# A dilated-attention and convolution encoder layer: values of two head pairs in one matmul, and a new order at three seams

**Trace summary.** How to read it: one execution, slowest core, us unless ns; L and a number is a source line. 1 busy time by engine, 2 the same in 40 slices (tenths; PEclk the granted TensorE clock), 3 DMA queues, 4 the chain that set the end, 5 groups by cost and what they waited for, 6 DMA issues and landing times.

```text
span 1554.0 us, 28999 instructions; the slowest of 8 cores (1552.1 to 1554.0 us)
## 1 busy us (share of the span) xinstructions
PE 1499.5 (96%) x11719; PEld 849.6 (55%) x11872; DVE 941.9 (61%) x1440; ACT 702.3 (45%) x1166; POOL 143.0 (9%) x286
## 2 busy tenths in 40 slices
PE   4999999999999999999999999999899999999996
PEld 2445445576576665566765567666344444444442
DVE  4677777335957657667477584685944444445444
ACT  4455454355655545655456454565422222222222
POOL 4121123000000000000000000001100000000001
PEclk9999999999999999999999999999999999999999
DMA  9755555322420321413215123153943333243224
GB/s 211 174 114 101 121 99 97 62 50 38 87 36 17 68 57 41 78 15 67 53 28 98 22 44 69 26 91 56 182 110 80 99 93 109 82 109 101 70 74 149
DMA packets 63014, 127.40 MB, mean 82 GB/s; under 512 B 8224, under 2 KB 29856, under 8 KB 62880
## 3 DMA queue, kind: packets, MB, share of 16 engines
q1 hardware_dynamic: 44544, 91.98, 22.4%
q0 software_dynamic: 18336, 33.56, 15.4%
HBM read 127.03 MB, written 32.05 MB: 102 GB/s over the span
## 4 chain that ended last, share of the span: by engine, by line
PE 87%; DVE 8%; ACT 2%; issue 2%; DMA 1%; SPq 0%; POOL 0%; POOLq 0%; DVEq 0%; ACTq 0%
PE ps L391 51%; PE ps L671 12%; PE ps L991 7%; PE ps L1017 6%; PE ps L774 6%; PE ps L737 3%; DVE X L810 3%; PE ps L436 1%; DMA X<-xw 1%; DVE X L748 1%; ACT X L381 1%; DVE X L789 1%; DVE X L831 1%; DVE X L384 1%; ACT X L744 1%
## 5 line engine op out<-in xcount | busy, mean ns | idle before, releaser
L391 PE MATMUL ps<-hnT,wbf 128*128 128x512 bf16 (+1 forms) x2903 | 652.3, 375 | 11.4 <-issue 2.8
L391 PEld LDWEIGHTS ps<-hnT,wbf 128*128 128x128 bf16 x3008 | 281.8, 98 | 318.1 <-issue 12.3
L381 ACT ACTIVATE X<-ps 128x512 bf16<-128x512 f32 (+2 forms) x320 | 219.2, 694 | 211.1 <-PE ps L391 209.0
L748 DVE TENSOR_TENSOR X<-X,et 128x512 bf16<-128x512 bf16 x384 | 159.6, 423 | 208.0 <-ACT X L744 198.4
L744 ACT ACTIVATE X<-ps 128x512 bf16<-128x512 f32 x384 | 208.0, 597 | 149.8 <-PE ps L737 143.7
L391 PE MATMUL ps<-hnT,X 128*128 128x512 bf16 (+1 forms) x1126 | 243.3, 367 | 1.7 <-DVE X L820 0.3
L671 PE MATMUL ps<-wbf,hnT 128*128 128x128 bf16 x3744 | 231.1, 222 | 0.0
L671 PEld LDWEIGHTS ps<-wbf,hnT 128*128 128x128 bf16 x3744 | 223.9, 123 | 1.0
L996 DVE SCALAR_TENSOR_TENSOR hnT<-hnT,ps 128x512 f32<-128x512 f32 x128 | 87.5, 686 | 150.8 <-PE ps L991 150.8
L391 PEld LDWEIGHTS ps<-hnT,X 128*128 128x128 bf16 x1152 | 107.8, 98 | 126.2 <-DVE X L820 0.8
L892 ACT ACTIVATE hnT<-ps,cf 128x512 f32<-128x512 f32 x128 | 87.4, 683 | 144.4 <-PE ps L391 144.3
(11 more groups left out here) (48 smaller groups left out, 875.6 us busy)
## 6 DMA issues: line engine op xcount, KB each, us to landing
X<-xw SPq DMA_DIRECT2D x80, 512.0 KB, 6.1
wbf<-w_in POOLq DMA_DIRECT2D x95, 256.0 KB, 6.0
y<-X SPq DMA_DIRECT2D x32, 512.0 KB, 3.8
X<-w_in POOLq DMA_DIRECT2D x17, 256.0 KB, 11.7
ga_s<-X SPq DMA_DIRECT2D x32, 128.0 KB, 3.2
X<-ga_s SPq DMA_DIRECT2D x8, 512.0 KB, 8.6
X<-gc_s SPq DMA_DIRECT2D x8, 512.0 KB, 9.5
gc_s<-X SPq DMA_DIRECT2D x24, 128.0 KB, 5.9
```

What stands on the lines that cost most here:

```text
L381: return op("act", lambda e: e.activation(out=out, in_=in_, func=AF.Copy), reads=reads, writes=writes)
L391: fns.append(lambda e, kt=kt: e.matmul(bv.cols(c0, n), lhsT=wf(kt), rhs=hnT.cols(kt * WT + t0, n), start=(kt == 0), stop=(kt == 7)))
L748: op("dve", lambda e, hh=hh, eoff=eoff: e.tensor_tensor(out=prv.ap(hh * 512, [[256, 2], [1, 256]]), in0=prv.ap(hh * 512, [[256, 2], [1, 25 ...
```

**Old kernel.**

- time, median of 3 runs: 1557.11 us (1556.49 to 1557.45)
- the profiled execution: 1555.58 us, span of the slowest core 1554.0 us
- spans of the 8 cores: 1552.1 to 1554.0 us
- granted TensorE clock, 8 cores: 0.993 to 0.995 of full speed
- PE busy: 1499.5 us (96%), 11,719 matmuls
- DVE / ACT / POOL busy: 941.9 (61%) / 702.3 (45%) / 143.0 us (9%)
- chain of waits: PE 87%, DVE 8%, ACT 2%, issue 2%, DMA 1%
- DMA: 127.40 MB, 102 GB/s of HBM traffic over the span

**Task.**

```python
def _layer(x, norm_g, w_in, b_gate, conv_w, w_attn_out, w_conv_out, w_o):
    hn = _rmsnorm(x, norm_g)
    proj = jnp.einsum('bsd,de->bse', hn, w_in)                   # [B,S,9216]
    q, k, v, z_a, hc, gb, gc, z_b, g = jnp.split(proj, _split_points(), axis=-1)
    ...
    for gi in range(N_GROUPS):          # (window, dilation) = (128,1), (512,4), (2048,16)
        ...                             # 8 heads of 64; each query sees 64 keys per side, dilation apart
        o, l = _dilated_band_attention(q[:, :, gi], k[:, :, gi], v[:, :, gi], dil, radius, slopes[gi])
    wts = jax.nn.softmax(jnp.stack(lses), axis=0)
    attn = jnp.einsum('gbsh,gbshd->bshd', wts, jnp.stack(outs))
    a = jnp.einsum('bsc,cd->bsd', jax.nn.silu(z_a) * attn, w_attn_out)
    u = gc * hc
    conv = conv_w[0] * up[:, :-2] + conv_w[1] * up[:, 1:-1] + conv_w[2] * up[:, 2:]
    c = jnp.einsum('bsc,cd->bsd', jax.nn.silu(z_b) * (gb * conv), w_conv_out)
    gates = jax.nn.sigmoid(g + b_gate)
    g_a, g_c = jnp.split(gates, N_BRANCH, axis=-1)
    return x + jnp.einsum('bsd,de->bse', g_a * a + g_c * c, w_o)   # then a last RMSNorm
```

**Patch.** For dilation 16 an even head pair now makes the values of its own and of the next head pair: the two 128-column weight blocks move as one matmul of 256 columns, two tiles to a bank (`vpair`). VectorE copies its own half into the value buffer, as before, and the other half into one of two staging buffers; that one is stored to DRAM (`v2_d`, 96 KB a store). The odd head pair has no dilation-16 value pieces and loads its values from there. All stores write one tracked resource, `R_v2`, so each waits for those before it.

The first step of the convolution now has transposes 4 and 5 ahead of its last projection, 6 and 7 after it and 8 after the step, where 4 stood ahead of it and 5 to 8 after the step; the odd ones of 5 to 8 are copied by ScalarE instead of VectorE. In the first chunk of the merge the steps go 0, 4, 1, 5, 2, 6, 3, 7 (the gates of 0 to 3 are made in the last unit), with other places for the gate weights, of which three blocks are loaded earlier. At the end the inputs of the last two output tiles have places of their own and are loaded earlier, the banks take turns in another order, and the last tile is added, squared, scaled and stored in two halves.

```diff
-        GA_ = [xb(16384, 4096, BF16), xb(40960, 4096, BF16)]
-        GC_ = [xb(20480, 4096, BF16), xb(45056, 4096, BF16)]
-        gx_ = [xb(24576 + 2048 * i, 2048, BF16) for i in range(8)]
+        GA_ = [xb(16384, 4096, BF16), xb(24576, 4096, BF16)]
+        GC_ = [xb(20480, 4096, BF16), xb(28672, 4096, BF16)]
+        gx_ = [xb(o_, 2048, BF16) for o_ in (45056, 47104, 34816, 32768, 36864, 38912, 40960, 43008)]
         g31_ = xb(81920, 2048, BF16)
+        vst_ = [xb(81920 + 768 * i, 768, BF16) for i in range(2)]
+        vst32 = [xr(81920 + 768 * i, 768, F32) for i in range(2)]
+        R_v2 = Res()
...
+        def unit_blocks(hp, g):
+            o = g * 512 + hp * 128
+            if g < 2:
+                return [C_Q + o, C_K + o, C_V + o]
+            if hp % 2:
+                return [C_Q + o, C_K + o]
+            return [C_Q + o, C_K + o, C_V + o, C_V + o + 128]
+
         wblocks = []
         for hp in range(4):
             for h in range(NHALF):
                 for g in GORD:
-                    for c in (C_Q, C_K, C_V):
-                        wblocks.append(c + g * 512 + hp * 128)
+                    wblocks += unit_blocks(hp, g)
...
-                cp = dve_copy if (i < 9 and i % 2) else act_copy
+                cp = dve_copy if (i < 5 and i % 2) else act_copy
...
+            if mid2 is not None:
+                mid2()
...
-                    conv_step(ct, c, (lambda: pipe([(TS, 4), (ES, 4)])) if stepi == 0 else None)
+                    if stepi == 0:
+                        conv_step(ct, c, lambda: pipe([(TS, 4), (TS, 5), (ES, 4), (ES, 5)]),
+                                  lambda: pipe([(TS, 6), (TS, 7), (ES, 6), (ES, 7)]))
+                        pipe([(TS, 8), (ES, 8)])
+                        stepi += 1
+                        continue
+                    conv_step(ct, c)
                     stepi += 1
-                    if stepi == 1:
-                        for i in range(5, 9):
-                            pipe([(TS, i), (ES, i)])
-                        continue
+                    p1_until(21.5 + (stepi - 8) * 1.3)
                     stores.pop(0)()
-                    p1_until(21.5 + (stepi - 8) * 1.3)
...
+                if sv is None:
+                    dma("sp", "d_vl%d" % par, vb.v.cols(0, nt * VB_T),
+                        bass.AP(v2_d, 16 * h * VB_T, [[48 * VB_T, 128], [1, nt * VB_T]]), reads=[R_v2], writes=vsub(0, nt))
+                    return
...
+            def vpair(t0):
+                def run():
+                    bk = next_pbank()
+                    bv = bank(bk)
+                    fns = []
+                    lo, hi = 10 ** 9, 0
+                    s0, s1 = min(sv, sv2), max(sv, sv2)
+                    oa, ob_ = (0, 128) if sv < sv2 else (128, 0)
+                    for tt in range(2):
+                        t = t0 + tt
+                        p0 = ks + 2048 * (t // 16) + t % 16
+                        lo, hi = min(lo, p0), max(hi, p0 + 127 * d + 1)
+                        for kk in range(8):
+                            fns.append(lambda e, tt=tt, kk=kk, p0=p0: e.matmul(
+                                bv.cols(tt * 256, 256), lhsT=hnT.ap(kk * WT + p0, [[d, 128]]),
+                                rhs=wbf.ap(s0 * 1024 + kk * 128, [[(s1 - s0) * 1024, 2], [1, 128]]),
+                                start=(kk == 0), stop=(kk == 7)))
+                    pe_group(fns, reads=[R_wbf[sv], R_wbf[sv2]] + hres(lo, hi), writes=[R_bank[bk]])
+                    dve_copy(vb.v.ap(t0 * VB_T, [[VB_T, 2], [128, 2], [1, 64]]),
+                             bv.ap(oa, [[256, 2], [64, 2], [1, 64]]), [R_bank[bk]], vsub(t0, 2))
+                    k = vsc["i"] % 2
+                    vsc["i"] += 1
+                    vst = vst_[k]
...
+                    dve_copy(vst.v.ap(0, [[VB_T, 2], [128, 2], [1, 64]]), bv.ap(ob_, [[256, 2], [64, 2], [1, 64]]),
+                             [R_bank[bk]], vst.r)
+                    dma("sp", "d_vs2%d" % k, bass.AP(v2_d, (16 * h + t0) * VB_T, [[48 * VB_T, 128], [1, 2 * VB_T]]),
+                        vst.v.cols(0, 2 * VB_T), reads=vst.r, writes=[R_v2])
+                return run
...
+            if g == 2:
+                vl = [(512, vpair(t0)) for t0 in range(nload, nt, 2)] if sv is not None else []
...
+                        c_weights_2(range(3))
...
-        c_weights_2()
+        c_weights_2(range(3, 8))
...
+        x3t_ = [xb(16384, 4096, F32), xb(20480, 4096, F32)]
+
+        def x3_slot(i):
+            return (4 + i - 30, x3t_[i - 30]) if i >= 30 else (i % 4, x3_[i % 4])
+
...
+        def out_last(i, b0):
...
+                op("dve", lambda e, xh=xh, bv=bv: e.scalar_tensor_tensor(
+                    out=xh, in0=bv.cols(0, 512), scalar=0.5, in1=xh, op0=ALU.mult, op1=ALU.add),
+                   reads=[R_bank[b0 + nh]] + xhr, writes=xhr)
+                op("act", lambda e, xh=xh, nh=nh: e.activation(out=junk_.v.cols(512 * nh, 512), in_=xh, func=AF.Square,
+                                                               accum_out=stat.cols(c0 + nh, 1)),
+                   reads=xhr, writes=junk_.r + [R_st])
+            op("pool", lambda e: e.tensor_tensor(out=stat.cols(c0, 1), in0=stat.cols(c0, 1), in1=stat.cols(c0 + 1, 1),
+                                                 op=ALU.add), reads=[R_st], writes=[R_st])
+            op("pool", lambda e: e.tensor_scalar(out=stat.cols(c0 + 1, 1), in0=stat.cols(c0, 1), scalar1=1.0 / D,
+                                                 scalar2=EPS, op0=ALU.mult, op1=ALU.add), reads=[R_st], writes=[R_st])
+            op("pool", lambda e: e.tensor_tensor(out=stat.cols(c0 + 2, 1), in0=stat.cols(c0 + 1, 1),
+                                                 in1=cf.cols(CF_MH, 1), op=ALU.pow), reads=[R_st, R_mh], writes=[R_st])
+            for nh in range(2):
+                xh, xhr = x3h[nh]
+                op("dve", lambda e, xh=xh, nh=nh: e.scalar_tensor_tensor(
+                    out=xh, in0=xh, scalar=stat.cols(c0 + 2, 1), in1=fgV.cols(512 * nh, 512),
+                    op0=ALU.mult, op1=ALU.mult), reads=xhr + [R_st] + R_et, writes=xhr)
+                dma("sp", "d_y%d" % (s - 2 * nh), bass.AP(y_d, 128 * i * D + 512 * nh, [[D, 128], [1, 512]]),
+                    xh, reads=xhr)
...
-            for dt_ in range(8):
+            for pos_ in range(8):
+                dt_ = (0, 4, 1, 5, 2, 6, 3, 7)[pos_] if c == 0 else pos_
                 merge_step(c, dt_)
...
+                if c == 7 and pos_ == 2:
+                    x3_load(30)
+                    x3_load(31)
...
-        for k in range(4):
-            out_tick((6, 0, 2, 4)[k])
+        b0 = (aring["i"] + 2) % 6
+        assert b0 % 2 == 0
+        for k in range(3):
+            out_tick((b0, 6, (b0 + 2) % 6)[k])
         out_fin(done["fin"])
+        out_last(31, (b0 + 4) % 6)
```

More of the change, by code:

```diff
@@ L207, in build_program @@
     k_d = [nc.dram_tensor("k_s%d" % g, [128, KOV[g] * 128], BF16) for g in range(3)]
+    v2_d = nc.dram_tensor("v2_s", [128, 48 * VB_T], BF16)
     v_d = [nc.dram_tensor("v_s%d" % g, [128, KOV[g] * VB_T], BF16) for g in range(3)]
@@ L227, in build_program @@
         dma_sem_names = (["d_w%d" % i for i in range(NWS)] + ["d_cw%d" % i for i in range(8)]
-                         + ["d_e0", "d_e1", "d_c", "d_c2", "d_gb", "d_fg", "d_wao", "d_wco", "d_g31"]
-                         + ["d_xa%d" % i for i in range(6)] + ["d_x3%d" % i for i in range(4)] + ["d_y%d" % i for i in range(4)]
+                         + ["d_e0", "d_e1", "d_c", "d_c2", "d_gb", "d_fg", "d_wao", "d_wco", "d_g31", "d_vs20", "d_vs21"]
+                         + ["d_xa%d" % i for i in range(6)] + ["d_x3%d" % i for i in range(6)] + ["d_y%d" % i for i in range(6)]
                          + ["d_ks%d" % i for i in range(3)] + ["d_vs%d" % i for i in range(3)]
@@ L309, in build_program @@
         wco_ = xb(8192, 8192, BF16)
-        GA_ = [xb(16384, 4096, BF16), xb(40960, 4096, BF16)]
-        GC_ = [xb(20480, 4096, BF16), xb(45056, 4096, BF16)]
-        gx_ = [xb(24576 + 2048 * i, 2048, BF16) for i in range(8)]
+        GA_ = [xb(16384, 4096, BF16), xb(24576, 4096, BF16)]
+        GC_ = [xb(20480, 4096, BF16), xb(28672, 4096, BF16)]
+        gx_ = [xb(o_, 2048, BF16) for o_ in (45056, 47104, 34816, 32768, 36864, 38912, 40960, 43008)]
         g31_ = xb(81920, 2048, BF16)
+        vst_ = [xb(81920 + 768 * i, 768, BF16) for i in range(2)]
+        vst32 = [xr(81920 + 768 * i, 768, F32) for i in range(2)]
+        R_v2 = Res()
+        vsc = {"i": 0, "pat": None}
         R_jk = Res()
@@ L485, in build_program, with conv_step @@
         stores = []
-        def conv_step(ct, c, mid=None):
+        def conv_step(ct, c, mid=None, mid2=None):
             k = cstep["i"] % 2
@@ L596, in k_start, with proj_pieces @@
             return OWN0 + NOWN * h - 64 * DIL[g]
-        def proj_pieces(u, sq, sk, sv):
+        def proj_pieces(u, sq, sk, sv=None, sv2=None):
             hp, h, g = units[u]
```

(80 more changed lines are left out.)

**Predicted.** TensorE was taken as the bound (busy in 96% of the span, 87% of the chain of waits); -13 - 3 - 1.5 - 4.5 + 4 + 5 = -13 us gave 1542 us, range 1531 to 1554.

**After the run.** Run time went up by 1.6%.

The changed kernel took 1581.01 us (median of 9 runs), the kernel before 1556.30 us (10 runs) beside it: ratio 1.0159, 95% interval 1.0147 to 1.0170, so 25 us slower. In some executions part of the cores ran at a lower granted clock and took longer, so the ratios, the differences and the times of the runs further down are taken from the other executions alone (their medians here: 1580.84 and 1556.11 us).

A forecast was written before the change was run, and what follows sets the result against it.

The forecast's parts named there:

- the sum: Whole kernel: -13 - 3 - 1.5 - 4.5 + 4 + 5 = -13 us, a little more if the stores are hidden.
- the chain of stores: Rival: a store link of 3.5 us or more holds VectorE and banks about 35 us; 1570 us; slower overall 0.09.
- The paired values: Dilation-16 value matmuls: 768 of 256 columns replace 1536 of 128, 96 us becomes 83 us, about 13 us off TensorE.
- The stores: Each pair of tiles ends in a chained store, about 2.75 us a link; free banks hide most, 4 us lost.
- the loss in the units in which the odd head pairs make no values: Odd head pairs' units without values: ScalarE's 1.09 + 1.19 us and a 0.6 us eviction against TensorE's 2.7 us; 5 us lost.
- The new merge order: Before the merge: the 3.93 us idle should mostly go, 3 us gained.
- The start: First convolution step: early transposes save 1 to 2 us of the 3.34 us wait, 1.5 us in the sum.
- The end: Last output tile: input came 2.3 us after its matmuls and it was then handled whole; 4.5 us gained.

**Why the prediction was wrong.**

The prediction was 1542 us, 14 to 15 us faster; the kernel became 25 us slower, 1581 us.

**The main cause: a wait that isn't needed, 24 to 27 us long.** Three gate weight blocks are loaded one unit earlier than before, and the third was put into the end of the key buffer of the last attention unit. That unit doesn't use this end, but its scores are made to wait for everything written to the buffer. So from the second item on TensorE stood until the block had landed, behind two loads of 1 MB, and came back to some 5 us at the lower clock; the last unit took 46 to 49 us where it took 20. With the scores waiting only for the key tiles in use, and nothing else changed, the kernel took 1551.7 us: 29 us less, and 4 us less than before the change. With the blocks issued ahead of the two loads, and the wait left in, the wait shrank to 12.5 to 16.7 us and the time to 1574.1 us, so what stands ahead of the block helps to set the wait's length; that what moves beside it on the other queue does too is an estimate from the bytes and the rate.

**The step that failed** is the sum, which put the three earlier loads and their new addresses at nothing, without a reason, though the diff shows them; they cost a wait of 24 to 27 us, and their removal as a wait brought back 29 us. Nor were they named as a way for the change to end slower: the only one named was the chain of stores, with 1570 us on it. The new addresses could have been held against the buffers of the last unit and against what its scores name as read. And the sum would have failed without them: 13 us were to be gained, and with the wait taken out it was 4, for the reasons below.

**The paired values: mechanism right, sizes wrong both ways.** Predicted was 13 us off TensorE, 4 us lost to the stores and 5 us to ScalarE in the units that make no values, so 4 us gained. With the paired values alone the gain was 1.4 us of 1556.1 (interval from 0.2 us lost to 3.0 gained), and attention was 1.5 to 3.2 us shorter in its trace. The 256-column matmuls took 109 ns (108 was predicted).

The stores cost TensorE nothing that shows: a store landed 1.70 us after the one before where they followed each other directly, less than the 1.97 us in which pairs were made, and not the 2.75 us taken from three chained loads of 128 KB. The even head pairs' units, which make the values of two, grew by the matmuls alone (12.1 us in the first half of the tokens; 256 matmuls at 109 ns less 256 at 62.4 ns are 11.9). The price put on a slow chain, 35 us for links of 3.5 us, was too low as well: 1.5 us over the 2 us of a pair is 36 us for 24 pairs, and the change makes 48 (768 matmuls, 16 a pair).

What was too small was the loss in the units in which the odd head pairs make no values. In the second half of the tokens such a unit, left with 8 projection pieces for its 8 items, should have shrunk by 8 us (128 matmuls of 62.4 ns) and shrank by 2.0 to 4.0; in the first half it lost 0.9 of 16 us. That is 10 to 14 us lost over the four units, where 5 were predicted; that the stores cost nothing made up for a part of it, which is luck. TensorE's waits in a second-half unit, after:

```profile
614.38 0.62 PE L838 MATMUL ps<-X 128*128 128x256 bf16 x6 [0.90 <-DVE X L812]
...
617.53 0.39 PE L801 MATMUL ps<-X 64*128 64x128 bf16 x6 [0.81 <-ACT X L808]
...
622.98 0.62 PE L838 MATMUL ps<-X 128*128 128x256 bf16 x6 [2.18 <-DVE X L812]
```

It waits for exponentials and the table products behind them, 3.9 us in these three lines; on this core ScalarE worked without a gap from 613.7 to 622.7 us, as the prediction's mechanism has it. Here the granted clock also fell (0.95 on average from 604 to 636 us, and the unit shrank by 2.4 us), while core 0 had the same waits at 1.00 and shrank by 4.0. How the loss is shared between ScalarE's evictions and the work that finalises the unit before, on ScalarE and VectorE, was not tried.

**The new merge order: wrong sign.** 3 us were to be gained, since gates would fill a 3.9 us wait; 2.7 us were lost in the first merge chunk. With the order put back, on top of the shorter key wait, that chunk took 49.6 us instead of 52.2 and the kernel 1548.1 instead of 1551.7 us. With the new order TensorE waited twice for VectorE, 2.1 and 3.2 us, and on the slowest core 2.9 us for loads; with the old one it waited 3.9 and 0.8 us for VectorE. That VectorE, with reciprocals of 1.75 us for the last unit in its queue, is what the seam runs on in either order is read from these waits and was not tried.

**The start: 5.2 us gained where 1.5 were predicted.** The transposes moved ahead were to save 1 to 2 us of a 3.34 us wait. That wait and the one after it, on core 0 before and after, and the granted clock of the same core from 34 to 46 us (last numbers of the rows: clock, DMA share, GB/s):

```profile
37.62 1.07 PE L436 MATMUL ps<-cbfs,X 128*128 128x128 bf16 x16 [3.34 <-DVE hnT L384]
40.21 10.11 PE L391 MATMUL ps<-hnT,wbf 128*128 128x512 bf16 x34 [1.52 <-ACT hnT L381]
34.00:46.00 12.00, 7.15 (x37) 3.31 (x36) 4.15 (x8) 2.64 (x3) 1.66 (x3) 0.72 1.07 186
...
34.73 0.61 PE L448 MATMUL ps<-cbfs,X 128*128 128x128 bf16 x8 [0.26 <-ACT hnT L393]
36.76 13.54 PE L403 MATMUL ps<-hnT,wbf 128*128 128x512 bf16 x61 [1.43 <-ACT hnT L393]
34.00:46.00 12.00, 10.31 (x69) 5.16 (x68) 5.97 (x13) 6.25 (x11) 3.72 (x8) 1.00 1.05 238
```

The two waits shrank by 3.2 us, more than was predicted, and with them went a spell at the lower clock: from 34 to 46 us the granted clock had been 0.72 of full speed on each of three cores, and on the same three it was 1.00, 1.00 and 0.86 after. The prediction had not counted the clock behind the waits. With the paired values alone, where the transposes are as before, the convolution took 278.6 us, so the gain is not theirs; which of the moves at the start brought it was not tried.

**The end: 1.0 us gained where 4.5 were predicted.** The output stage was 1.6 us shorter on every core; the earlier input loads and the banks' new turn were not tried apart. The halves of the last tile gave nothing, since their adds stood in VectorE's order behind the scaling of the tile before, which waits for GpSimd. With that scaling moved behind the adds the end took 9.3 to 9.6 us, not 11.9.

**What to carry to other kernels.**

When a load is moved earlier into a buffer that is "free by then", look up which later instructions name that buffer as an operand or a dependency, not which bytes they use: a wait tracked by whole buffers turns an early load into a stall as long as the load's way through the queue. Put every new address and every moved load of a change into the sum as a rival with its own price, and estimate that price from the bytes in flight, those of other queues with them, over the rate that the trace shows. A link of a chain is read where one transfer waits for the last, not from the mean of a stretch in which the transfers wait for work. And in an in-order engine a shorter tail needs its operations ahead of others that wait.

**What the runs showed of the hardware.**

How soon the third block landed went with the traffic in flight: in the changed kernel 4.46 MB moved from 1072 to 1100.5 us (156 GB/s), with the blocks issued first 2.71 MB in 17.5 us (155 GB/s), 1.05 MB of both on the other queue. A store of 96 KB in a chain, each waiting for the one before, came every 1.70 us, where three chained loads of 128 KB had taken about 2.75 us each. And a 128-column matmul came every 62.4 ns with the dilation-16 weights, whose columns lie 32 bytes apart, and every 55.8 ns with the weights of dilations 4 and 1; with 256 columns it came every 109 ns on the same dilation-16 weights.
